# Value projection on raw transposed input, with the row factor put in behind it

### Which function is being tuned?

```python
def rms_norm(x, g):
    y = x * lax.rsqrt(jnp.mean(x * x, axis=-1, keepdims=True) + 1e-6)
    return y * g

qkv = rms_norm(h, a_norm[i]) @ a_w_qkv[i]      # (256, 1024) @ (1024, 3072)
q, k, v = jnp.split(qkv, 3, axis=-1)
o = stick_breaking_attention(q, k, v)          # 16 heads of 64
h = h + o @ a_w_o[i]
h = h + hierarchical_moe(rms_norm(h, ffn_norm[layer]), ...)   # 4 groups of 8 experts
# layer 1: sliding-window attention and another mixture of experts; then a last rms_norm
```

### What does the change do?

The host also lays out the input transposed, as `x_t` (128 by 8 x 256). The first transfers bring the small parameters, then blocks of `x_t` alternating with blocks of the first value weights (2, 2 and 4 blocks of k), then the second value weights, and only then the rows `h`. VectorE multiplies the transposed blocks by the norm weights into `xTa`, and the value projection reads these, without the row factor; that is multiplied in as the values leave PSUM. TensorE no longer transposes the rows here. For queries and keys the row factors are spread over all partitions by two products of a matrix of -1 with the negated factors on a diagonal, between the two tiles of the second value half, and VectorE multiplies raw columns, norm weights and factors in one instruction for each block, into `xT`. The matmuls that keep TensorE busy at the start are 4 and not 6.

```diff
@@ -48,7 +48,9 @@
 SLOTS_GROUP = 3 * NE
 N_A, N_B = 8, 5
 
-WARM_START = 6
+WARM_START = 4
+
+FIRST_BLOCKS = ((0, 2), (2, 4), (4, 8))
 WARM_LAST = (3, 3, 3)
 EPS = 1e-6
 FAR = 10000.0
...
@@ -233,6 +235,9 @@
         tri = cut(N_TRI)
         ntri, nones, strict, capc = (tri[:, P * i:P * (i + 1)] for i in range(4))
         maskc = strict
+        diag = cut(T * P).rearrange("p (t n) -> p t n", t=T)
+        unread_a = ring[:, SCR_A + 1, 0:T * D].rearrange("p (t n) -> p t n", t=T)
+        xTa = oT
 
 
         cut = cutter(ring[:, SCR_B:SCR_B + 2, :].rearrange("p b n -> p (b n)"), 2 * SLOT)
...
@@ -451,13 +461,16 @@
                     sp_.wait_ge(freed, its * SLOTS_GROUP + used)
                 sp_.dma_start(slot(b)[:, 0:n], src[:, 0:n]).then_inc(landed[b], 16)
 
-            sp_.dma_start(h[:, 0, :], x[0, 0:P, :]).then_inc(x_in[0], 16)
             sp_.dma_start(par[:, 0:A_REST], small_in[:, 0:A_REST]).then_inc(const_in, 16)
-            sp_.dma_start(h[:, 1, :], x[0, P:2 * P, :]).then_inc(x_in[1], 16)
-            half = SLOT // 2
-            sp_.dma_start(slot(0)[:, 0:half], w_a[0, :, 0:half]).then_inc(first_in, 16)
-            sp_.dma_start(slot(0)[:, half:SLOT], w_a[0, :, half:SLOT]).then_inc(landed[0], 16)
-            load(1, w_a[1])
+            flat_xt = xT[:, :, :].rearrange("p k n -> p (k n)")
+            for i, (k0, k1) in enumerate(FIRST_BLOCKS):
+                r = slice(SEQ * k0, SEQ * k1)
+                sp_.dma_start(flat_xt[:, r], x_t[:, r]).then_inc(xt_in[i], 16)
+                r = slice(512 * k0, 512 * k1)
+                sp_.dma_start(slot(A_AT[0])[:, r], w_a[0, :, r]).then_inc((*first_in, landed[A_AT[0]])[i], 16)
+            load(A_AT[1], w_a[1])
+            for t in range(T):
+                sp_.dma_start(h[:, t, :], x[0, P * t:P * (t + 1), :]).then_inc(x_in[t], 16)
             sp_.dma_start(tri, small_in[:, A_TRI:A_TRI + N_TRI]).then_inc(tri_in, 16)
             sp_.dma_start(par[:, A_REST:N_FIXED], small_in[:, A_REST:N_FIXED]).then_inc(params_in, 16)
             for i in range(2, N_A):
...
@@ -586,14 +599,14 @@
                     rows_stand(act, n, t)
                 if n in (1, 3) and t:
                     act.wait_ge(squared, T * n + t)
-                unread = (v_rows[:, t, :], after_attention, q_rows[:, t, :], after_attention,
+                unread = (unread_a[:, t, :], after_attention, q_rows[:, t, :], after_attention,
                           flat_x[:, t, :])[n]
                 nc.scalar.activation(unread, rows, ACT.Square,
                                      accum_out=ss[:, 0, t:t + 1]).then_inc(squared, 1)
 
             def store_transposed(n, t, gains):
 
-                act.wait_ge(xt_psum, T * n + t + 1)
+                act.wait_ge(xt_psum, T * (n - 1) + t + 1)
                 for gi, dst in gains:
                     src = ps[:, 2 * t, :].rearrange("p (k q) -> p k q", k=4)
                     if gi is None:
...
@@ -609,9 +622,6 @@
 
             for t in range(T):
                 square(0, t)
-            act.wait_ge(const_in, 16)
-            for t in range(T):
-                store_transposed(0, t, [(0, xT)])
             act.wait_ge(zeroed, 1)
 
             def qk_store(m):
...
@@ -780,16 +790,32 @@
             V.memset(cnt[:, :], 0.0).then_inc(y_dve, 1)
 
 
+            dve.wait_ge(const_in, 16)
+            for i, (k0, k1) in enumerate(FIRST_BLOCKS):
+                dve.wait_ge(xt_in[i], 16)
+                for k in range(k0, k1):
+                    last = V.tensor_scalar(xTa[:, k, :], xT[:, k, :], gain[:, 0, k:k + 1], None, ALU.mult)
+                last.then_inc(gained, 1)
             for t in range(T):
                 dve.wait_ge(rstd_done, t + 1)
-                V.tensor_scalar(v_rows[:, t, :], h[:, t, :], ss[:, 2, t:t + 1], None, ALU.mult
-                                ).then_inc(xn_done, 1)
-            dve.wait_ge(const_in, 16)
-            store_transposed(0, [(0, xT)])
-            for i in range(4):
+                V.tensor_scalar(diag[:, t, :], ident, ss[:, 2, t:t + 1], -1.0, ALU.mult, ALU.mult
+                                ).then_inc(diag_done, 1)
+
+            def store_v(i):
                 t, half = i % 2, i // 2
                 dve.wait_ge(v_psum, i + 1)
-                V.tensor_copy(v_rows[:, t, 512 * half:512 * (half + 1)], ps[:, 4 + i, :]).then_inc(v_done, 1)
+                V.tensor_scalar(v_rows[:, t, 512 * half:512 * (half + 1)], ps[:, 4 + i, :],
+                                ss[:, 2, t:t + 1], None, ALU.mult).then_inc(v_done, 1)
+
+            store_v(0)
+            store_v(1)
+            dve.wait_ge(rstd_row, 1)
+            for k in range(KD):
+                last = V.scalar_tensor_tensor(out=xT[:, k, :], in0=xT[:, k, :], scalar=gain[:, 0, k:k + 1],
+                                              in1=ps[:, B_ROW, 0:SEQ], op0=ALU.mult, op1=ALU.mult)
+            last.then_inc(normed, 1)
+            store_v(2)
+            store_v(3)
 
             dve.wait_ge(params_in, 16)
             dve.wait_ge(tri_in, 16)
...
@@ -1103,48 +1129,51 @@
 
             def transpose_rows(n):
 
-                src = v_rows if n == 0 else h
                 for t in range(T):
-                    if n == 0:
-                        pe.wait_ge(xn_done, t + 1)
-                    else:
-                        rows_stand(pe, n, t)
+                    rows_stand(pe, n, t)
                     for k in range(KD):
                         last = nc.tensor.transpose(ps[:, 2 * t + k // 4, P * (k % 4):P * (k % 4 + 1)],
-                                                   src[:, t, P * k:P * (k + 1)], ident)
+                                                   h[:, t, P * k:P * (k + 1)], ident)
                     last.then_inc(xt_psum, 1)
 
             def xt_stands(n, t):
 
-                pe.wait_ge(xt_act, T * n + t + 1)
-                pe.wait_ge(xt_dve, T * n + t + 1)
+                pe.wait_ge(xt_act, T * (n - 1) + t + 1)
+                pe.wait_ge(xt_dve, T * (n - 1) + t + 1)
 
 
 
             pe.wait_ge(zeroed, 1)
             for _ in range(WARM_START):
                 MM(ps[:, 7, 0:SEQ], qT[:, 0, 0:P], qT[:, 0, :], start=True, stop=True)
-            pe.wait_ge(const_in, 16)
-            transpose_rows(0)
-            def project_v(t, half, k0=0, k1=KD):
+            def project_v(half, k, t):
 
                 wv = slot(A_AT[half]).rearrange("p (k n) -> p k n", k=KD)
+                return MM(ps[:, 4 + 2 * half + t, :], xTa[:, k, P * t:P * (t + 1)], wv[:, k, :],
+                          start=k == 0, stop=k == KD - 1)
+
+            for i, (k0, k1) in enumerate(FIRST_BLOCKS):
+                pe.wait_ge(gained, i + 1)
+                if k1 == KD:
+                    wait_a(pe, 0)
+                else:
+                    pe.wait_ge(first_in[i], 16)
                 for k in range(k0, k1):
-                    last = MM(ps[:, 4 + 2 * half + t, :], xT[:, k, P * t:P * (t + 1)], wv[:, k, :],
-                              start=k == 0, stop=k == KD - 1)
-                if k1 == KD:
-                    last.then_inc(v_psum, 1)
-
-            pe.wait_ge(first_in, 16)
-            for t in range(T):
-                xt_stands(0, t)
-                project_v(t, 0, 0, KD // 2)
-            wait_a(pe, 0)
-            for t in range(T):
-                project_v(t, 0, KD // 2)
+                    for t in range(T):
+                        last = project_v(0, k, t)
+                        if k == KD - 1:
+                            last.then_inc(v_psum, 1)
             wait_a(pe, 1)
             for t in range(T):
-                project_v(t, 1)
+                for k in range(KD):
+                    last = project_v(1, k, t)
+                last.then_inc(v_psum, 1)
+                if t == 0:
+                    pe.wait_ge(tri_in, 16)
+                    pe.wait_ge(diag_done, T)
+                    for u in range(T):
+                        last = MM(ps[:, B_ROW, P * u:P * (u + 1)], nones, diag[:, u, :], start=True, stop=True)
+                    last.then_inc(rstd_row, 1)
 
             def project_out(layer, i, its=None, m0=0, m1=KD):
 
...
@@ -1164,6 +1193,7 @@
                 if i < PAIRS:
                     m = i
                     wait_a(pe, 2 + m // 2)
+                    pe.wait_ge(normed, 1)
                     if m >= 2:
                         pe.wait_ge(qk_done, m - 1)
                     w = slot(A_AT[2 + m // 2]).rearrange("p (k n) -> p k n", k=KD)
...
@@ -1496,6 +1526,7 @@
     v = {n: np.asarray(a) for n, a in inputs.items()}
     arrays = {
         "in_x": np.ascontiguousarray(v["x"]),
+        "in_xt": np.ascontiguousarray(in_slots(v["x"][0].T, slice(None)).reshape(P, KD * SEQ)),
         "in_small": small_parameters(v["a_norm"], v["ffn_norm"], v["kv_norm"], v["b_norm"],
                                      v["moe_w_group"], v["moe_w_router"], v["moe_b_group"],
                                      v["moe_b_router"], v["b_sinks"]),
```

(13 more changed lines are left out.)

### What did one profiled run look like?

One profiled execution on the slowest core, in us unless ns is written; L12 is line 12 of the kernel. 1 busy time (PEld: TensorE's weight loads), 2 busy tenths in 40 slices (PEclk: granted clock), 3 DMA queues, 4 the chain that ended last, 5 costly groups with the idle time before them and its releaser, 6 DMA issues.

```text
span 1128.6 us, 18471 instructions
## 1 busy us (share of the span) xinstructions
PE 866.7 (77%) x7850; PEld 482.1 (43%) x7850; DVE 177.5 (16%) x486; ACT 234.0 (21%) x545; POOL 17.9 (2%) x38
## 2 busy tenths in 40 slices
PE   8999998886657656775669999888567766686656
PEld 4688554453224323442335555445223432253223
DVE  1023231111001100110003523111000110011001
ACT  2066523121001200120002333213000210021001
POOL 0000000000000000000001100000000000000000
PEclk9999999998889988998899999999888987798878
DMA  9972278999999999999999945999999999999996
GB/s 377 429 300 76 82 291 330 427 429 428 428 429 428 428 429 429 428 430 428 427 427 427 425 163 206 410 428 428 429 428 429 429 429 430 428 428 428 428 427 264
DMA packets 31278, 432.80 MB, mean 383 GB/s; under 512 B 3472, under 2 KB 3728, under 8 KB 4880
## 3 DMA queue, kind: packets, MB, share of 16 engines
q1 hardware_dynamic: 31248, 432.38, 91.0%
HBM read 431.31 MB, written 1.05 MB: 383 GB/s over the span
## 4 chain that ended last, share of the span: by engine, by line
DMA 36%; PE 33%; SPq 25%; ACT 2%; DVE 2%; issue 2%; DVEq 0%; POOL 0%; POOLq 0%; ACTq 0%
DMA ring<-in_w_moe 35%; SPq L452 25%; PE ps L1306 6%; PE ps L1173 5%; PE ps L1158 5%; PE ps L1356 3%; PE ps L1133 2%; PE ps L1380 2%; PE ps L1294 2%; PE ps L1282 2%; PE ps L1253 1%; PE ps L1406 1%; PE ps L1443 1%; PE ps L1113 1%; PE ps L1214 1%
## 5 line engine op out<-in xcount | busy, mean ns | idle before, releaser
L1306 PE MATMUL ps<-ring,xT 128*32 128x256 f32 x4096 | 288.7, 434 | 145.6 <-DMA ring<-in_w_moe 135.4
L1306 PEld LDWEIGHTS ps<-ring,xT 128*32 128x32 f32 x4096 | 136.4, 122 | 288.4 <-DMA ring<-in_w_moe 177.4
L1356 PE MATMUL ps<-ring,hT 128*32 128x256 f32 x2048 | 147.6, 437 | 49.0 <-DMA ring<-in_w_moe 36.5
L1356 PEld LDWEIGHTS ps<-ring,hT 128*32 128x32 f32 x2048 | 73.6, 122 | 104.6 <-issue 57.4
L671 ACT ACTIVATE sil<-ps 128x128 f32<-128x128 f32 x64 | 17.7, 277 | 379.2 <-PE ps L1306 379.2
L965 DVE COPY oT<-ps 32x256 f32<-32x256 f32 x128 | 53.3, 417 | 265.1 <-PE ps L1356 264.2
L678 ACT ACTIVATE oT<-ps 32x256 f32<-32x256 f32 x128 | 48.1, 376 | 196.5 <-PE ps L1356 195.7
L960 DVE TENSOR_TENSOR sil<-sil,ps 128x128 f32<-128x128 f32 x64 | 18.4, 287 | 399.7 <-ACT sil L671 399.7
L1282 PE MATMUL ps<-oT 128*128 128x512 f32 x128 | 60.6, 617 | 8.5 <-DVE oT L965 8.5
L1294 PE MATMUL ps<-oT,h 128*128 128x256 f32 x256 | 58.9, 383 | 1.5 <-DVE oT L945 1.5
L1158 PE MATMUL ps<-ring,oT 128*128 128x512 f32 x128 | 56.9, 597 | 0.0
(11 more groups left out here) (148 smaller groups left out, 518.5 us busy)
## 6 DMA issues: line engine op xcount, KB each, us to landing
ring<-in_w_moe SPq DMA_DIRECT2D x192, 2048.0 KB, 49.1
ring<-in_w_a SPq DMA_DIRECT2D x7, 2048.0 KB, 27.5
ring<-in_w_b SPq DMA_DIRECT2D x4, 2048.0 KB, 41.9
ring<-in_w_a SPq DMA_DIRECT2D x2, 1024.0 KB, 8.9
h<-in_x SPq DMA_DIRECT2D x2, 512.0 KB, 4.6
ring<-in_w_b SPq DMA_DIRECT2D x1, 1024.0 KB, 41.9
out<-h SPq DMA_DIRECT2D x4, 256.0 KB, 2.1
ring<-in_final_norm SPq DMA_DIRECT2D x1, 512.0 KB, 39.8
```

The source lines that it names most:

```text
L1306: last = MM(ps[CAP * j:CAP * (j + 1), B_GU, 0:2 * P].rearrange("p (u f) -> p u f", u=2), xg[:, kk, CAP * e:CAP * (e + 1)], w[:, :, k, P * ...
L1356: last = MM(ps[CAP * c:CAP * (c + 1), B_Y, 0:256], hT[:, b, CAP * j:CAP * (j + 1)], w[:, j, 256 * c:256 * (c + 1)], start=j == 0, stop=j = ...
```

### How long did it take before?

| | us |
|---|---|
| median of 3 runs | 1128.93 |
| lowest and highest | 1127.11, 1131.37 |
| the profiled execution's own time | 1130.43 |
| its span | 1128.6 |
| PE busy (77% of the span) | 866.7 |
| DVE busy (16%) | 177.5 |
| ACT busy (21%) | 234.0 |
| POOL busy (2%) | 17.9 |

### Did it help?

Change in run time: -0.26%.

The changed kernel takes 1127.03 us (median of 20 executions, 1125.28 to 1128.73), the kernel before, timed beside it, 1131.1 us (20 executions, 1127.11 to 1131.99). The medians are 4.07 us apart. The ratio is 0.9974 with a 95% interval of 0.9966 to 0.9982: about 2.9 us less (2.0 to 3.8), which is a real gain and one of under 0.5%. The 1128.93 us of the kernel before, from which the prediction started, were the median of three executions; the median of twenty is 2.2 us higher. The profiled execution took 1126.08 us with a span of 1124.3 us, against 1130.43 and 1128.6.

What follows compares the result with a forecast made beforehand. TensorE was taken to bound attention, the transfers the rest from about 226 us. Value products end at 6.2 + 27.5 + 0.45 + about 1.5 = 35.7 us, against 40.44 for queries and keys before: gain 4.8, so 1124 us, range 1120.5 to 1128.

Steps and rivals of the forecast that it cites:

- What bounds the start: Attention up to the first experts: TensorE sets the pace, DMA engines 52% busy between 54 and 110 us for want of buffers.
- The start itself: First value product: needs 0.85 MB of parameters, transposed input and weights, and starts at 6.2 us instead of 12.39.
- The 1.5 us for a low clock after the gap behind the first small products: Value products: a gap after the shorter warm-up likely brings the lower clock back, adding about 1.5 us.
- Carried whole to the end: From queries and keys to the kernel's end: the 4.8 us gained at the start moves everything behind by the same amount.
- The slow rival, 1135 us: Queries and keys start several us after 40.4, from late rows or piecemeal first blocks; slower by over 0.5% had chance 0.04.

### Why was the prediction right in direction and too large in size?

The forecast was 1124 us: a gain of 4.8 us, taken off 1128.93 us. Measured were 1127.03 us against 1131.1 us for the kernel before. Of the 3.0 us between 1124 and 1127.03, 2.2 us are the base, a median of three executions that twenty did not bear out. The rest is the gain, which was put too high: the medians are 4.07 us apart, the means 3.4, and the ratio of 0.9974 gives 2.9 us (2.0 to 3.8).

- **What bounds the start: right.** The claim was that attention runs at TensorE's pace while the transfers stop for want of buffers, so that an earlier start moves everything behind it. The lead of 5.73 us at queries and keys (34.71 against 40.44 us) was still 5.74 us at the first product of the experts (165.07 against 170.81 us). With the value products held back to 12.0 us and the rest of the change left in, the kernel took 1131.34 us, 1.001 of the kernel before (1.0001 to 1.002), against 0.9969 (0.9958 to 0.9979) for the change. **The main cause of the gain is that the first value product starts at 6.6 to 6.9 us instead of 12.4 us, because it no longer waits for the rows, their factor and their transposes.**
- **The start itself: right within 0.4 us.** It was put at 6.2 us and came at 6.56 us; the blocks that followed arrived in time (their multiplies began at 7.56 and 10.30 us, where the blocks were put at 9 and 12.5), and the factor (on its diagonal at 22.7 us) and the pass for queries and keys (done at 31.1 us) stayed under the value products.
- **The 1.5 us for a low clock after the gap behind the first small products: a term that is 0 or about 1.7.** In one execution the instructions of the value products were 0.43 us apart from the second on; in another of the same kernel about 0.85 us until 10.3 us, and queries and keys started 1.98 us later (0.3 of it from the start). The engine had done the same before in both, four small products until 5.3 us and then nothing. In a third execution with the same start, of the changed kernel with small instructions added only far behind the start, the gap was longer (1.76 us against 1.30 and 1.58) and the full clock came at 4.6 us, so the gap alone does not bring the low clock. With six products ahead and a gap of 0.58 us the full clock came at 5.3 us, and the kernel took 1126.2 us (5 executions, ratio 0.9959, 0.9946 to 0.9973): whether that is better than four is open. The page "TensorE: Matmul & The Clock Gate" of the Trainium skill, Part 1, says that the gate's window runs on its own and does not begin with the kernel, so that the moment of the switch varies; the three traces agree that it varies, with 4.6, 6.0 and 10.3 us. The page puts the variation at 500 ns to either side; here it was more, and the measurement decides. The lead was 5.7 or 3.75 us in the two traces of the changed kernel, and that the 4.8 us of the prediction lie between them is luck: neither execution had it.
- **"Carried whole to the end": this is the step that failed.** The prediction let the lead of the new start pass to the end without loss, and put nothing in the sum for what the rest of the change does to the transfers behind. In the first trace the lead fell from 5.74 to 5.28 us in the first group of layer 0, to 5.09 us on the way through layer 1's attention and routing, to 4.3 us in the first group of layer 1, and stayed there; in the second it fell from 3.75 to 2.28 us. The two traces so end 3.3 us ahead on average, close to the measured gain. The prediction also had the transfers set the pace from 226 us to the end; between 640 and 706 us TensorE was busy for 61.8 us and the transfers for 55%, so they took over twice, and the lead was cut each time.
- **It is the rest of the change that costs it, and not a lead that wears off.** With only the early start taken away the kernel took 1.1 us more than the kernel before (0.1 to 2.3 by the interval), although it was still half a us early at queries and keys. Against the two traces of the changed kernel its delay of 5.21 and 3.24 us there was 5.70 and 3.67 us at the last expert: between kernels with the same transfers a difference at the start was handed on whole.
- **Where the 1.5 us goes that the lead loses.** In the stretches that the transfers set, a product waits for the last of the sixteen landings of its buffer. That one came 1.5 and 1.2 us (layers 0 and 1) behind their mean in the kernel before and 1.9 and 2.0 us in the changed one, and the loss of lead in the first groups was these differences within 0.04 us, and within 0.2 us in the seven other traces. The lag was 1.34 to 1.48 and 1.23 to 1.62 us in three traces with the old start, 1.73 to 1.93 and 1.76 to 2.48 us in six with the new one. So some tenths of layer 1's 0.74 us lie within what kernels with the old start show among themselves.
- **Why the lag is larger stays open.** It is not the volume: the kernel before with 1 MB more took 1.0004 of its time (0.9993 to 1.0015) with a lag of 1.46 and 1.50 us. It is not the place of TensorE's and ScalarE's programs: with some instructions added to the changed kernel, so that the rest of these programs stands where it stood before, the lag was 1.73 and 1.90 us and the ratio 0.9976. Moving VectorE's program in the kernel before gave 1.34 and 1.62 us, which rules it out for layer 0 and leaves it open for layer 1. What is left is the order and the sizes of the first transfers, the timing of the stages, or the two together. That the lag rises at times when 16 KB pieces of program are fetched was seen in the traces, and not isolated.
- **The slow rival, 1135 us**, in which the late rows hold up queries and keys, did not come: the factor stood 4.5 us before the product that spreads it.

### What carries over to other kernels?

Where a stage at the start runs at an engine's pace and the transfers behind it are idle for part of the time, a lead won there is handed on in full through that stage; price the stages behind it that the transfers set by the last landing of a buffer, and not by the bytes. If the change also reorders the first transfers, give that a term of its own in the sum: here it was about 1 to 1.6 us. A factor that belongs to the rows of a product can be put in as the product leaves PSUM, and if a second consumer needs it on the other axis, its spreading can be hidden under products that do not need it. Compare two traces of the same kernel before a gain of a few us is split into terms: here they differed by 2 us in the first 11 us. Take the base from as many executions as the result will have: here a median of three was 2.2 us below that of twenty.

### What did the runs show of the hardware that was not expected?

- After the same work at the start TensorE's full clock was on record from 4.6, 6.0 and 10.3 us in three executions. Between the last two, of one program, that is worth 1.7 us, as each value instruction takes 0.85 or 0.43 us.
- The sixteen landings of a 2 MB buffer were 2.1 to 3.5 us apart in steady state, 0.4 to 0.7 of the 4.9 us that a buffer takes at 428 GB/s. Within one trace the lag of the last landing stays within 0.06 us of its mean over 200 us once the transfers are never idle (41 buffers), and changes in the tens of us after they start again.
- Thirteen more small products at the start (32 and not 19) came with a stop of 3.17 us in the middle of sixteen transposes at 602 us, with a granted clock of 0.63 and 0.55 in the two stretches behind it (605.7 to 614 us), and the stage between the two layers' experts took 125.1 and not 119.2 us. A change of a program's length can cost more than the work that was added.
